# A transformer step on eight cores: ten feed-forward weight slabs cast on load in the first round, and another order of the start

### Which function is being tuned?

```python
mod = (silu(c) @ w_mod + b_mod).reshape(-1, 6, D)      # shift1 scale1 gate1 shift2 scale2 gate2
u = layer_norm(x) * (1 + scale1) + shift1
q, k, v, p = split(u @ w_in)                           # 8 query heads, 2 key/value heads, 1024 pool columns
q, k = rope(rms_norm(q)), rope(rms_norm(k))            # rope on latent tokens only
attn = softmax(q @ [k_cached, k].T / sqrt(128)) @ [v_cached, v]
pool = pool_mixer(p, w_pool) * pool_scale
x1 = layer_norm(alpha * x + gate1 * ([attn, pool] @ w_out)) * ln1_g + ln1_b
u2 = layer_norm(x1) * (1 + scale2) + shift2
h = square(relu(u2 @ w_ff1))                           # w_ff1 2048 x 8192
x2 = layer_norm(alpha * x1 + gate2 * (h @ w_ff2)) * ln2_g + ln2_b   # w_ff2 8192 x 2048
```

### What was edited?

Ten slabs (4, 7, ..., 31) are no longer cast into the scratch ahead of the feed-forward part. In its first round GpSimd's queue loads their halves from the float32 weights, cast on the way, straight into the ring; SyncE's queue then stores each half from the ring to the scratch for rounds two to five, and the next load into that buffer waits for that store too. Attention is left with 12 conversions, one a block. The `w_mod` slices go through three buffers; the third lies where the key/value slab of `w_in` is loaded later, which now waits for slice 5. Transposes of tiles 2 and 3 and their statistics move to later slots, the first slices' matmuls to slots somewhat earlier. VectorE shifts four raw tiles at the shift point and the other three in later slots, one in each.

```diff
-F_AT = [-2, -1, 14, 18, G_POOL + 2, G_POOL + 4, G_POOL + 8]
-F_ST = [-5, -4, 10, 14, G_POOL, G_POOL + 1, G_POOL + 6]
-SCALE_AT = [20, 24, 28, 31, G_POOL + 3, G_POOL + 6, G_POOL + 10, G_POOL + 13]
+F_AT = [-2, -1, G_POOL, G_POOL + 1, G_POOL + 3, G_POOL + 5, G_POOL + 8]
+F_ST = [-5, -4, 24, 28, G_POOL, G_POOL + 1, G_POOL + 6]
+SCALE_AT = [18, 22, 27, 31, G_POOL + 3, G_POOL + 6, G_POOL + 10, G_POOL + 13]
...
+DIRECT = list(range(4, 32, 3))
+SLABS = [_s for _s in range(32) if _s not in DIRECT]
+CONV_SLOTS = [(_z, 1) for _z in range(11)] + [(10, 2)]
...
-        mslab = [big[:, R1 + o:R1 + o + 4096].bitcast(BF16).rearrange("p (k n) -> p k n", n=2048) for o in (4096, 8192)]
+        mslab = [big[:, R1 + o:R1 + o + 4096].bitcast(BF16).rearrange("p (k n) -> p k n", n=2048) for o in (4096, 8192, 0)]
...
-                    for y in range(N_RAW):
+                    for y in range(4):
+                        dve_shifted(e, y)
+                for y in range(4, N_RAW):
+                    if n == G_SHIFT + y + 1:
                         dve_shifted(e, y)
...
             for s in range(8):
-                if s >= 2:
-                    e.wait_ge(s_mp, s - 1)
-                e.dma_start(out=mslab[s % 2], in_=mod_rows(4 * (s % 4), 4, 1 - s // 4)).then_inc(d_ms[s % 2], 16)
+                if s >= 3:
+                    e.wait_ge(s_mp, s - 2)
+                e.dma_start(out=mslab[s % 3], in_=mod_rows(4 * (s % 4), 4, 1 - s // 4)).then_inc(d_ms[s % 3], 16)
                 if s == 3:
                     e.dma_start(out=bands_sb, in_=bands).then_inc(d_bands, 16)
+            e.wait_ge(s_mp, 6)
             e.dma_start(out=W5[:, KV, :, :], in_=wslab(w_in, W_COL[KV])).then_inc(d_w[KV], 16)
...
                         e.dma_start(out=xf, in_=x1s[r:r + 128, :]).then_inc(d_xf, 16)
+                        for sl in DIRECT:
+                            if m == 0 and (0, 16, 19, 23)[t] <= sl < (16, 19, 23, 32)[t]:
+                                direct_half(e, 2 * sl)
+                                direct_half(e, 2 * sl + 1)
...
+        def half_free(e, i):
+            if i >= 5:
+                p = i - 10 if i >= N_HALF - 3 else i - 5
+                e.wait_ge(HALF[p][1], HALF[p][2])
+                if p < 64 and p // 2 in DIRECT:
+                    e.wait_ge(d_st[p % 2], stored(p))
+
+        def direct_half(e, i):
+            half_free(e, i)
+            e.dma_start(out=half_v[i % 5], in_=f32_half(i // 2, i % 2)).then_inc(d_dir[i % 2], 16)
+
+        def sp_store_half(e, i):
+            e.wait_ge(*half_here(i))
+            e.dma_start(out=HALF[i][0], in_=half_v[i % 5]).then_inc(d_st[i % 2], 16)
...
             for i in range(3, len(HALF)):
-                sp_half(e, i)
+                if i >= 64 or i // 2 not in DIRECT:
+                    sp_half(e, i)
+                if 4 <= i < 68 and (i - 4) // 2 in DIRECT:
+                    sp_store_half(e, i - 4)
```

More of the change, by code:

```diff
@@ L247, in build_program @@
         d_w = [sem("d_w%d" % i) for i in range(5)]
-        d_ms = [sem("d_ms%d" % i) for i in range(2)]
+        d_ms = [sem("d_ms%d" % i) for i in range(3)]
         d_x = [sem("d_x%d" % i) for i in range(2)]
@@ L262, in build_program @@
         d_half = [sem("d_half%d" % i) for i in range(5)]
+        d_dir = [sem("d_dir%d" % i) for i in range(2)]
+        d_st = d_rope
         d_x2 = [sem("d_x2%d" % i) for i in range(4)]
@@ L413, in build_program, with conv_count, f32_half @@
         conv += [(16 + ds * 4 + kq, wslab(w_ff2, ds * 512, kq * 16)) for ds in range(4) for kq in range(4)]
+        def conv_count(n, i):
+            return 16 * (n // 8 + (1 if i < n % 8 else 0))
+        def f32_half(sl, h):
+            v = conv[sl][1]
+            return v[:, 8 * h:8 * h + 8, :]
         def hs_before(m, sl, h):
@@ L432, in half_buf, with is_direct, stored, half_here @@
             return i - N_HALF + 13 if N_HALF - 8 <= i < N_HALF - 5 else i % 5
+        def is_direct(i):
+            return i < 64 and i // 2 in DIRECT
+        def stored(i):
+            return 16 * len(range(i % 2, N_SEQ, 2)) + 16 * (DIRECT.index(i // 2) + 1)
+        def half_here(i):
+            if is_direct(i):
+                return d_dir[i % 2], 16 * (DIRECT.index(i // 2) + 1)
+            return d_half[i % 5], 16 * sum(1 for x in range(i % 5, i + 1, 5) if not is_direct(x))
         def group_free(n):
@@ L500, in pe_mod_first @@
                 e.wait_ge(s_mv, 1)
-            e.wait_ge(d_ms[s % 2], 16 * (s // 2 + 1))
+            e.wait_ge(d_ms[s % 3], 16 * (s // 3 + 1))
             for kk in range(4):
@@ L504, in pe_mod_first @@
                 for q in range(4):
-                    m = e.matmul(PSB[5][32 * q:32 * q + 32, :], lhsT=cpad[:, kc, :], rhs=mslab[s % 2][:, kk, q * 512:(q + 1) * 512],
+                    m = e.matmul(PSB[5][32 * q:32 * q + 32, :], lhsT=cpad[:, kc, :], rhs=mslab[s % 3][:, kk, q * 512:(q + 1) * 512],
                                  start=(kc == 0), stop=(kc == 15), tile_position=(0, 32 * q))
@@ L774, in pe_mlp @@
                     for h in range(2):
-                        e.wait_ge(d_half[i % 5], 16 * (i // 5 + 1))
+                        e.wait_ge(*half_here(i))
                         for j in range(4):
@@ L819, in pe_mlp @@
                     elif t == 0:
-                        e.wait_ge(d_half[z], 16 * ((i + q) // 5 + (1 if q < 5 else 0)))
+                        e.wait_ge(*half_here(i + q if q < 5 else i + q - 5))
                     for kc in range(8):
@@ L1551, in load_conv @@
                 e.wait_ge(d_cv8[k % 8], 16 * (k // 8))
-            e.dma_start(out=scr(conv[k][0]), in_=conv[k][1]).then_inc(d_cv8[k % 8], 16)
+            e.dma_start(out=scr(SLABS[k]), in_=conv[SLABS[k]][1]).then_inc(d_cv8[k % 8], 16)
         def pool_startup(e):
@@ L1617, in pool_attention @@
             for z in range(11):
[L1618 to L1621, removed]
+                for y in range(3):
+                    e.wait_ge(s_S, U_BEG[JOB_B0 + z] + (4, 22, 30)[y])
+                    if (z, y) in CONV_SLOTS:
+                        load_conv(e, N_CONV1 + CONV_SLOTS.index((z, y)))
+                    if z < 8 and y < 2:
                         load_mod(e, 16 + 2 * z + y)
@@ L1847, in sp_half @@
             else:
-                if i >= 5:
-                    p = i - 10 if i >= N_HALF - 3 else i - 5
-                    e.wait_ge(HALF[p][1], HALF[p][2])
+                half_free(e, i)
                 if i == 32:
                     for k in range(8):
-                        e.wait_ge(d_cv8[k], 16 * 4)
+                        e.wait_ge(d_cv8[k], conv_count(len(SLABS), k))
+                if 64 <= i < 128 and i % 64 // 2 in DIRECT:
+                    e.wait_ge(d_st[i % 2], stored(i % 64))
             e.dma_start(out=half_v[z], in_=HALF[i][0]).then_inc(d_hx if z >= 5 else d_half[z], 16)
@@ L1867, in sp_tail @@
                     for i in range(8):
-                        e.wait_ge(d_cv8[i], 16 * 2)
+                        e.wait_ge(d_cv8[i], conv_count(sum(1 for s in SLABS if s < 16), i))
                     for i in range(3):
```

### Where does the old version spend its time?

One profiled execution on the slowest core, in us unless ns is written; L12 is line 12 of the kernel. 1 busy time (PEld: TensorE's weight loads), 2 busy tenths in 40 slices (PEclk: granted clock), 3 DMA queues, 4 the chain that ended last, 5 costly groups with the idle time before them and its releaser, 6 DMA issues.

```text
span 4031.6 us, 54408 instructions; the slowest of 8 cores (3991.7 to 4031.6 us)
## 1 busy us (share of the span) xinstructions
PE 3791.6 (94%) x19261; PEld 1684.3 (42%) x19261; DVE 1292.0 (32%) x2515; ACT 1468.6 (36%) x2602; POOL 258.9 (6%) x275
## 2 busy tenths in 40 slices
PE   3789999999989899789999999999999999999998
PEld 2334444333333333334444444444444444444443
DVE  4366775111323223651221322123121322222113
ACT  3246776887767777321110221012110211012101
POOL 0000110100000000560000000000000000000000
PEclk8888999999999999899999999999999999999999
DMA  9948898976999998547444564446444565456443
GB/s 175 197 87 151 158 169 133 169 136 101 143 147 158 145 155 142 207 164 237 156 169 154 180 219 167 157 167 225 171 169 147 187 214 179 151 171 226 148 156 124
DMA packets 227694, 666.27 MB, mean 165 GB/s; under 512 B 53176, under 2 KB 149912, under 8 KB 168168
## 3 DMA queue, kind: packets, MB, share of 16 engines
q1 hardware_dynamic: 120184, 463.40, 35.1%
q0 software_dynamic: 107248, 199.40, 31.5%
HBM read 741.49 MB, written 125.89 MB: 215 GB/s over the span
## 4 chain that ended last, share of the span: by engine, by line
PE 79%; DMA 6%; DVE 5%; ACT 5%; issue 3%; POOL 2%; SPq 0%; another core or an unknown queue 0%; DVEq 0%; ACTq 0%; POOLq 0%
PE ps L781 27%; PE ps L798 26%; PE ps L641 6%; PE ps L658 5%; PE ps L691 4%; PE ps L555 3%; PE ps L666 2%; DMA x1s<-big 1%; ACT big L1013 1%; PE ps L541 1%; DVE big L1090 1%; PE ps L473 1%; ACT big L846 1%; PE ps L822 1%; DMA mixs<-big 1%
## 5 line engine op out<-in xcount | busy, mean ns | idle before, releaser
L781 PE MATMUL ps<-big 128*128 128x512 bf16 x5120 | 1107.8, 379 | 7.1 <-DMA big<-wsc 7.1
L798 PE MATMUL ps<-big 128*128 128x512 bf16 x4864 | 1053.2, 379 | 9.5 <-DVE big L1502 9.5
L781 PEld LDWEIGHTS ps<-big 128*128 128x128 bf16 x5120 | 501.4, 98 | 612.7 <-issue 10.0
L798 PEld LDWEIGHTS ps<-big 128*128 128x128 bf16 x4864 | 474.9, 98 | 580.7 <-issue 11.9
L1013 ACT ACTIVATE big<-ps,big 128x1024 bf16<-128x1024 f32 x584 | 630.6, 1112 | 170.7 <-PE ps L641 168.3
L1054 ACT ACTIVATE big<-ps 128x512 f32<-128x512 f32 x320 | 191.1, 597 | 1174.2 <-PE ps L781 1171.1
L1502 DVE TENSOR_TENSOR big<-big 128x512 bf16<-128x512 f32 x320 | 220.8, 692 | 810.3 <-ACT big L1054 810.3
L641 PE MATMUL ps<-big 128*128 128x512 bf16 x1168 | 352.3, 384 | 27.3 <-ACT big L1013 23.8
L555 PE MATMUL ps<-big 128*128 128x512 bf16 x1504 | 358.4, 395 | 0.0
L658 PE MATMUL ps<-big 128*128 128x512 bf16 x1168 | 349.5, 381 | 4.7 <-DVE big L1326 4.5
L691 PE MATMUL ps<-big 128*128 128x512 bf16 x1280 | 312.9, 385 | 10.7 <-DMA big<-mixs 10.7
(11 more groups left out here) (144 smaller groups left out, 2242.2 us busy)
## 6 DMA issues: line engine op xcount, KB each, us to landing
big<-wsc SPq DMA_DIRECT2D x320, 1024.0 KB, 5.0
wsc<-w_ff POOLq DMA_DIRECT2D x32, 2048.0 KB, 44.5
big<-xs SPq DMA_DIRECT2D x48, 1024.0 KB, 12.9
big<-x1s POOLq DMA_DIRECT2D x36, 1024.0 KB, 19.0
big<-w_mod POOLq DMA_DIRECT2D x32, 1024.0 KB, 28.5
x1s<-big SPq DMA_DIRECT2D x20, 1024.0 KB, 8.5
big<-w_mod POOLq DMA_DIRECT2D x8, 2048.0 KB, 31.4
ys<-big POOLq DMA_DIRECT2D x16, 1024.0 KB, 6.5
```

Source lines behind the costliest of these rows:

```text
L781: m = e.matmul(PSB[j], lhsT=half_v[i % 5][:, kc, j * 128:(j + 1) * 128], rhs=uT2[:, 8 * h + kc, :], start=(h == 0 and kc == 0), stop=(h == ...
L798: m = e.matmul(PSB[4 + t], lhsT=hT[:, q * 8 + kc, t * 128:(t + 1) * 128], rhs=half_v[i % 5][:, kc, :], start=(q == 0 and kc == 0), stop=(q ...
```

### How long did it take before?

| | |
|---|---|
| time, median of 3 (lowest to highest) | 4026.12 us (4018.90 to 4027.49) |
| the profiled execution: time, span of its slowest core | 4033.12 us, 4031.6 us |
| spans of the 8 cores | 3991.7 to 4031.6 us |
| TensorE busy | 3791.6 us, 94% |
| VectorE, ScalarE, GpSimd busy | 32%, 36%, 6% |
| DMA moved | 666.27 MB, mean 165 GB/s |
| HBM read, written | 741.49 MB, 125.89 MB |
| chain that ended last | PE 79%, DMA 6%, DVE 5%, ACT 5% |

### What happened to the run time?

New time over old: 1.0104, so slower.

The kernel takes 4061.73 to 4068.06 us in the three undisturbed executions against 4018.90 to 4027.49 us before: ratio 1.0104, 95% interval 1.0084 to 1.0124. It is 42 us slower (1.04% of 4024).

The account below looks back on a forecast made before the run. DMA and VectorE were taken to hold TensorE back in the first 260 us, TensorE to bound the first feed-forward round at 6.9 us per weight half. Sum: 4026 - 13 + 7 = 4020 us, range 4002 to 4040.

Parts of the forecast that it names:

- In steady state the engines are 0.45 busy, so I expect those halves to land in time.: Feed-forward round one: direct halves behind the first pair land within four halves, 27.6 us, so no stall is expected from them.
- the 27.6 us allowed: Feed-forward round one: a direct half must land within four weight halves, 27.6 us, at 6.9 us of TensorE time each.
- The first pair, one stall of 7 us: Feed-forward round one: the first direct pair, queued behind residual and table loads at DMA share 0.99, stalls TensorE once, 7 us.
- Attention: ten conversions fewer are worth 0: Attention: ten conversions leave it, but TensorE does not wait for them there, so the gain is 0.
- The start, -13 us: First 260 us: 4 us from the third slice buffer and 9 us from shifting four tiles first, together -13 us.
- the 4 us allowed: Start: the third slice buffer can gain only the DMA engines' idle 9% of 40 us, 4 us.
- The strongest way to slower: Feed-forward: casting halves take 28.5 us or more, ten pairs stall 25 us plus the first stall, 4045 us; slower chance 0.25.

### Why was the prediction wrong?

The forecast was 4020 us with 4002 to 4040 as its range, a small gain near the edge; the kernel took 4061.73 to 4068.06 us, 1.04% more than before. The main cause: the weight halves that GpSimd's queue now loads directly came too late to TensorE, which waited 57.2 us for them on the slowest core in the first feed-forward round, and more than half of that because of where two pairs stood in GpSimd's queue. With the pairs of slabs 16 and 19 alone moved one place ahead, the ratio to the kernel before went from 1.0104 to 0.9993.

- **"In steady state the engines are 0.45 busy, so I expect those halves to land in time."** This step, that the halves behind the first pair would be in time because the engines have room, failed. On the length of a load it came close: the median casting half landed in 16.1 us, inside the 27.6 us allowed, though the engines were busier than assumed (0.74 from 1860 to 2000 us), and on the slowest core one half of slab 10 took 32.8 us and cost 6.4 us. But it asked only how long a load takes, not when it is issued. In the diff, the pairs of slabs 16 and 19 stand behind loads of the next round's tiles, each of which waits for the tile before it to be normalised, and VectorE takes that tile up only after the products of the first matmul phase. The pair of slab 16 was issued at 2014.0 us, 8.7 us after it was needed, and took 11.1 us. TensorE waited 20.1 us for it and 10.6 us for that of slab 19; with both pairs one place ahead no core had either wait. The diff and the slot order of VectorE had all that was needed to see this; the forecast did not follow the waits ahead of these loads.
- **The first pair, one stall of 7 us.** That this pair would stall was right, the size was not, and its place in the queue was only part of the cause. The pair stands behind 8 MB of loads while the engines are full. Its second half took 48.3 us from issue, and the longest wait of the first matmul was 18.2 us on the slowest core. With slabs 16 and 19 already earlier, converting slab 4 ahead shortened the first matmul phase by 26.3 us. Putting its pair in front of the other loads did little: 272.4 us against 273.1, and 249.7 against 257.4 with slabs 16 and 19 earlier. Its stores then shared the engines with those loads and held up the next pair. The forecast left out that a direct half also has to be stored before its buffer is free.
- **Attention: ten conversions fewer are worth 0.** Wrong in the other direction. The kernel before waited there for modulation halves in GpSimd's queue, 6 to 29 us a core, and the waits that the forecast drew on end at 420 us. With 12 conversions these waits are gone and the stretch is 21.9 us shorter; with the new start alone and 22 conversions they were back.
- **The start, -13 us.** Too much. TensorE was 5.0 us ahead when attention began. The slice waits fell by more than the 4 us allowed, from 23.4 to 16.4 us on core 1. The wait of 9.3 us for VectorE's first context read went, but on the same core TensorE then waited 8.4 us to transpose a context unit and 6.6 us for the key/value slab of `w_in`, which is now loaded behind slice 5. The new start alone gave a ratio of 0.9994 (0.9981 to 1.0007).
- **The strongest way to slower**, all ten pairs stalling 2 to 3 us because casting loads are slow, 4045 us, named the right side for another reason. The long waits of the slowest core, 18.2, 20.1 and 10.6 us, stood at three of the ten pairs; with slab 4 converted ahead and slabs 16 and 19 earlier, the other direct slabs ran with one wait of 5.1 us on one core of eight, at a ratio of 0.9938 (0.9898 to 0.9978).

The new wait in the start is read off two views of core 1 after the change, the waits from 200 to 270 us,

```profile
PE ps L586 <- ACT big L963: 8.4, 1, 8.4
```

and the chain there (start, us, what):

```profile
204.35 6.28 DMA cvo<-big
...
213.12 6.83 DMA cvo<-big
...
222.43 2.00 DMA cvo<-big
...
225.41 0.27 ACT big L963
225.81 0.37 PE ps L586 x2
```

The four context value tiles leave through one buffer, and each waits for the store of the one before it (`cvo<-big`). Freeing VectorE made this chain the next limit; that this is the cause of the smaller gain is read from the chain and was not tested by itself.

### What carries over to other kernels?

A load that TensorE needs by a certain time has to be judged by its place in the issuing queue: list every wait that stands ahead of it in program order and say when each is met, before asking how fast the transfer is. A load that is cast on the way and then stored has two transfers on its buffer's cycle; keep such loads out of the stretch where other loads already fill the engines. And a queue that serves two streams, here conversions and modulation halves, can hold up the second one in a stage that otherwise looks bound by TensorE: read the waits of the whole stage before pricing it at nothing.

### What did the runs show of the hardware?

The idle time costs more than itself. In the two windows with long waits the granted clock was 0.86 and 0.85, and it was 1.00, the level of 2.4 GHz, from 2100 to 2200 us, where TensorE was busy without a break. Right behind the wait of 20.1 us, from 2025.3 to 2030 us, it was 0.50, the level of 1.2 GHz, and from 2035 to 2070 us 1.00 again. What that cost can be read on the slowest core: behind the start of the second matmul it waited 10.6 us but took 1971.9 us instead of 1956.2, 15.7 us more. The other 5.1 us are busy time of the second matmul: 1058.3 us in all with the two waits, 1053.2 us before the change and again on the slowest core of the run in which the pairs of slabs 16 and 19 were issued earlier.

The Trainium skill's "DMA: Bandwidth & Descriptors", section "Queues, rings and completion order", says that each DMA engine takes turns between the queues that it has work for. Issuing slab 4's pair ahead of the residual and table loads instead of behind them, with slabs 16 and 19 earlier in both kernels, fits that: the total to be moved stayed, and a wait taken from one transfer came up in the stores and the next pair (23.73 and 27.00 us).
